# MLP down product of a streaming encoder: seven half-size products by Strassen's scheme, with the up product's output stored to DRAM

## The edit

The down product of each layer is done after the whole up product instead of in turn with it. The contraction is taken in pairs of 128-row tiles, the outputs in two halves of 512 features and the tokens in two halves of 528; seven products of half-size blocks (Strassen's scheme in Winograd's form) take the place of eight. For this VectorE forms four combinations of hidden blocks, and all eight blocks of a pair are stored to DRAM; of these, seven are read back for the down product, in 8 chunks of two pairs each. GpSimd forms four combinations of weight blocks and the low parts; ScalarE makes the high parts of weights and hidden blocks, VectorE the low parts of hidden blocks. A product tile is 528 columns wide and lies across two PSUM banks, 352 columns in the first and 176 in the second, so each weight block is used by a matmul of 352 and one of 176 columns; four such tiles rotate through the 8 banks. VectorE adds each to one of seven sums per output row; in the last chunk the order is by output row, and VectorE and GpSimd put the sums together. The norm after the first layer's MLP takes the rows in the new order.

The core of the diff (hunks and lines left out at each mark):

```diff
+NPAIRS = FF // 256
+NCHK = 8
+HN = NT // 2
+QN = HN // 2
+PT_L = 28 * NCHK
+BLK = [0, 2, 4, 5, 6, 7, 3]
+S_AT = {2: 0, 3: 1, 4: 2, 6: 3}
 TOPK = 256
...
+        def pair_banks(L, t):
+            b = 2 * ((0, 3, 1, 2), (2, 3, 1, 0))[L][t % 4]
+            return PS[:, b:b + 2, :].rearrange("p b n -> p (b n)")[:, 512 - CH:512 - CH + HN]
+        def down_tile(pe, L, t, q, m, dt=0):
+            pe.wait_ge(pt_free, PT_L * L + t - 3 + dt) if PT_L * L + t >= 4 else None
+            out = pair_banks(L, t)
+            for i in range(2):
+                for n, (a, b) in enumerate(((0, 0), (0, 1), (1, 0))):
+                    for c0, c1 in ((0, CH), (CH, HN)):
+                        mm = pe.matmul(out[:, c0:c1], w2[q][i][:, a, m * P:(m + 1) * P],
+                                       Bq[q][:, b, i, c0:c1], start=(i == 0 and n == 0),
+                                       stop=(i == 1 and n == 2))
+            mm.then_inc(pt_done, 1)
+        def pe_down(pe, L, j0):
+            evacuated(pe, j0 + 30)
+            def operands(c, q, d=0):
+                pe.wait_ge(wl_done, 14 * (NCHK * L + c) + 2 * q + 2 + d * 14)
+                pe.wait_ge(bl_done, 7 * (NCHK * L + c) + q + 1 + d * 7)
+            def chunk(c, d=0):
+                for q in range(7):
+                    operands(c, q, d)
+                    for m in range(4):
+                        if c == 0 and q == 0 and m == 2:
+                            evacuated(pe, j0 + 31)
+                        down_tile(pe, L, 28 * c + 4 * q + m, q, m, d * 28)
+            chunk(0)
+            with pe.Fori(0, 6) as i:
+                chunk(1, i)
+            for m in range(4):
+                for n, q in enumerate(LAST):
+                    if m == 0:
+                        operands(7, q)
+                    down_tile(pe, L, 196 + 7 * m + n, q, m)
+        LAST = [0, 1, 2, 3, 4, 5, 6]
...
+            def w_high(c, q, d=0):
+                K = NCHK * L + c
+                slot = (L + 0) % 2
+                for i in range(2):
+                    st = stage[:, (slot + i) % 2, :]
+                    if q in S_AT:
+                        act.wait_ge(s_rdy, 8 * K + 2 * S_AT[q] + i + 1 + d * 8)
+                    else:
+                        act.wait_ge(v_stage[i], 16 * (K + 1) + d * 16)
+                    x = {0: st[:, 0:512], 1: st[:, 1024:1536], 4: st[:, 512:1024], 5: st[:, 1536:2048]}.get(q, Sx[i][:, :])
+                    act.activation(w2[q][i][:, 0, :], x, ACT.Copy).then_inc(wh_done, 1)
+            def b_high(c, q, d=0):
+                act.wait_ge(b_ld[q], 16 * (NCHK * L + c + 1) + d * 16)
+                act.activation(Bq[q][:, 0, :, :], B_raw[q][:, :, :], ACT.Copy).then_inc(bh_done, 1)
+            def prepare(c, d=0, first=False):
+                for q in range(7):
+                    act.wait_ge(pt_done, PT_L * L + 28 * (c - 1) + 4 * q + 4 + d * 28)
+                    if q == 0 and not first:
+                        b_high(c - 1, 6, d)
+                    w_high(c, q, d)
+                    if q:
+                        b_high(c, q - 1, d)
...
+            def combine(i, d=0):
+                x = ob[i % 2]
+                n = 4 * (16 * L + i)
+                dve.wait_ge(s_done, 2 * (16 * L + i) + 2 + d * 2)
+                dve.tensor_tensor(x[:, 4, :], x[:, 1, :], x[:, 0, :], ALU.subtract).then_inc(t_done, 1)
+                dve.tensor_tensor(x[:, 6, :], x[:, 3, :], x[:, 1, :], ALU.subtract).then_inc(t_done, 1)
+                dve.wait_ge(t_done, n + 1 + d * 4)
+                dve.tensor_tensor(x[:, 5, :], x[:, 3, :], x[:, 4, :], ALU.subtract).then_inc(t_done, 1)
+                dve.wait_ge(t_done, n + 3 + d * 4)
+                dve.tensor_tensor(x[:, 7, :], x[:, 2, :], x[:, 5, :], ALU.subtract).then_inc(t_done, 1)
+            def up(i, d=0, stored=True):
+                if stored:
+                    dve.wait_ge(hid_st[i % 2], 16 * (8 * L + i // 2) + d * 8)
+                evacuate(i, 0, d)
+                evacuate(i, 1, d)
+                combine(i, d)
+            def b_low(n, d=0):
+                q = n % 7
+                n += 7 * NCHK * L
+                dve.wait_ge(bh_done, n + 1 + d * 7)
+                dve.tensor_tensor(Bq[q][:, 1, :, :], B_raw[q][:, :, :], Bq[q][:, 0, :, :].bitcast(F32),
+                                  ALU.subtract).then_inc(bl_done, 1)
+            def down(t, q, m, d=0, first=False):
+                dve.wait_ge(pt_done, PT_L * L + t + 1 + d * 28)
+                x, src = target(q, m), pair_banks(L, t)
+                if first and q not in TARGET:
+                    ins = dve.tensor_copy(x, src)
+                else:
+                    ins = dve.tensor_tensor(x, src, x, ALU.add)
+                ins.then_inc(pt_free, 1)
...
+            with dve.Fori(0, 6) as i:
+                for q in range(7):
+                    for m in range(4):
+                        down(28 + 4 * q + m, q, m, i)
+                    b_low(7 + q + 5, i)
...
+            def last(m, before=()):
+                t0 = 196 + 7 * m
+                own = PT_L * L + t0
+                a1, a5, a6 = (aux[:, m, x, :] for x in range(3))
+                x11, x12, x21, x22 = (xT[:, k + m, n:n + HN] for k in (0, 4) for n in (0, HN))
+                down(t0, 0, m)
+                down(t0 + 1, 1, m)
+                down(t0 + 2, 2, m)
+                down(t0 + 3, 3, m)
+                if m == 0:
+                    b_low(55)
+                dve.wait_ge(pt_free, own + 4)
+                ch.link(dve.tensor_tensor(a6, a6, a1, ALU.add))
+                down(t0 + 4, 4, m)
+                dve.wait_ge(pt_free, own + 5)
+                dve.tensor_tensor(x22, x22, a6, ALU.add).then_inc(cb_u, 1)
+                dve.wait_ge(cb_u, 4 * L + m + 1)
+                dve.tensor_tensor(x21, x21, x22, ALU.add).then_inc(cb_x, 1)
+                dve.wait_ge(cb_x, 4 * L + m + 1)
+                down(t0 + 5, 5, m)
+                dve.wait_ge(cb, 16 * L + 4 * m + 4)
+                down(t0 + 6, 6, m)
...
+            def ffn_units(L, u0, j0, wu, wd):
+                def store(i, d=0, o=0):
+                    sp_.wait_ge(t_done, 4 * (16 * L + i) + 4 + d * 4)
+                    sp_.dma_start(hid_rows[:, bass.ds(d + i, 1), :] if o else hid_rows[:, i:i + 1, :],
+                                  ob_row[i % 2][:, :, :]).then_inc(hid_st[i % 2], 16)
+                def down_weights(k, d=0):
+                    K, i = NCHK * L + k // 2, k % 2
+                    if k < 2:
+                        sp_.wait_ge(w_split, u0 + 15 + k)
+                    else:
+                        sp_.wait_ge(wl_done, 14 * (K - 1) + 13 + i + d * 14)
+                    src = wd[:, bass.ds(d * 4 + 2 * k, 2), :] if k >= 4 else wd[:, 2 * k:2 * k + 2, :]
+                    sp_.dma_start(stage_dn[(u0 + k) % 2], src).then_inc(v_stage[i], 16)
+                def hidden(c, q, d=0):
+                    src = hid_blk[:, BLK[q], bass.ds(d * 2 + 2 * c, 2), :] if c >= 2 else hid_blk[:, BLK[q], 2 * c:2 * c + 2, :]
+                    sp_.dma_start(B_raw[q][:, :, :], src).then_inc(b_ld[q], 16)
+                def chunk(c, d=0):
+                    down_weights(2 * c, d)
+                    down_weights(2 * c + 1, d)
+                    for q in range(7):
+                        sp_.wait_ge(pt_done, PT_L * L + 28 * (c - 1) + 4 * q + 4 + d * 28)
+                        hidden(c, q, d)
+                for n in range(4):
+                    weights(u0 + n, wu[:, :, n * 256:(n + 1) * 256])
+                with sp_.Fori(0, 6) as i:
+                    for n in range(2):
+                        store(n, i * 2, 1)
+                        weights(u0 + 4 + n, wu[:, :, bass.ds(i * 512 + (4 + n) * 256, 256)], du=i * 2)
+                store(12)
+                down_weights(0)
+                store(13)
+                down_weights(1)
+                sp_.wait_ge(hid_st[0], 16 * (8 * L + 1))
+                sp_.wait_ge(hid_st[1], 16 * (8 * L + 1))
+                hidden(0, 0)
+                hidden(0, 1)
+                store(14)
+                sp_.wait_ge(job_done, j0 + 32)
+                for q in range(2, 7):
+                    hidden(0, q)
+                store(15)
+                chunk(1)
+                with sp_.Fori(0, 6) as i:
+                    chunk(2, i)
...
+            def split_down(c, L, u0, d=0):
+                K = NCHK * L + c
+                st = [stage[:, (u0 + i) % 2, :] for i in range(2)]
+                for q in range(7):
+                    for i in range(2):
+                        a11, a21, a12, a22 = (st[i][:, 512 * x:512 * x + 512] for x in range(4))
+                        if q == 2:
+                            if c == 0 and i == 0:
+                                evacuated(pool, (J_F0, J_F1)[L] + 30)
+                                evacuated(pool, (J_F0, J_F1)[L] + 31)
+                            pool.wait_ge(v_stage[i], 16 * (K + 1) + d * 16)
```

(218 more changed lines are left out.)

64 lines of the change are left out of this document (28 added, 36 removed).

## What the kernel has to compute

```python
D_MODEL = 1024
D_FF = 4 * D_MODEL
def sq_relu_ffn(h, w1, w2):
    return jnp.square(jax.nn.relu(h @ w1)) @ w2
...
    for i in range(DEPTH):          # DEPTH = 2
        ...
        xp = xp + mp
        xs = xs + ms
        xp = xp + sq_relu_ffn(rms_norm(xp, norm_ffn_g[i]), w_ffn1[i], w_ffn2[i])
        xs = xs + sq_relu_ffn(rms_norm(xs, norm_ffn_g[i]), w_ffn1[i], w_ffn2[i])
```

## Baseline

| | before |
|---|---|
| median of 3 runs | 2593.98 us |
| profiled execution, span | 2593.0 us |
| PE busy | 2533.6 us (98%) |
| DVE busy | 1195.4 us (46%) |
| POOL busy | 1083.1 us (42%) |
| ACT busy | 600.5 us (23%) |
| chain that ended last, by engine | PE 91%, DVE 5% |
| granted TensorE clock from 1900 to 2500 us | 1.00 (2.4 GHz) |
| DMA, mean | 52 GB/s |

### Profiler output for the unedited kernel

The page is one execution under the profiler, slowest core; times in us unless marked ns, Lnnn a source line. Parts: engine busy times, 40 slices in busy tenths (PEclk is TensorE's granted clock), DMA queues, the critical chain, the costliest instruction groups (busy, mean ns, idle before and its releaser), DMA issues.

```text
span 2593.0 us, 38698 instructions
## 1 busy us (share of the span) xinstructions
PE 2533.6 (98%) x16459; PEld 2402.8 (93%) x16459; DVE 1195.4 (46%) x1596; ACT 600.5 (23%) x892; POOL 1083.1 (42%) x899
## 2 busy tenths in 40 slices
PE   8999999999999999999999999989999999999998
PEld 7999866999999999999978997679999999999998
DVE  4333389443333323333468888753433333433324
ACT  4200277221101011010238823641201101101010
POOL 4423256334443344433442424945344433444331
PEclk9999999999999999999999998999999999999999
DMA  6111210211111111111041111011111111111111
GB/s 219 34 49 35 84 49 2 84 49 50 49 33 48 49 49 48 33 49 49 21 145 33 34 50 54 2 75 43 49 49 49 32 49 49 49 49 32 49 33 67
DMA packets 93117, 134.17 MB, mean 52 GB/s; under 512 B 13214, under 2 KB 78838, under 8 KB 92503
## 3 DMA queue, kind: packets, MB, share of 16 engines
q1 hardware_dynamic: 90374, 115.40, 13.9%
q10 hardware_dynamic: 2640, 17.31, 1.7%
HBM read 113.16 MB, written 18.73 MB: 51 GB/s over the span
## 4 chain that ended last, share of the span: by engine, by line
PE 91%; DVE 5%; POOL 1%; ACT 1%; issue 1%; DMA 0%; SPq 0%; DVEq 0%; ACTq 0%
PE PS L247 80%; PE PS L906 1%; PE PS L967 1%; PE PS L1316 1%; PE PS L944 1%; PE PS L1345 1%; PE PS L1285 1%; POOL Lb L1680 1%; PE PS L589 1%; DVE Z L1581 0%; DVE score L1478 0%; PE PS L911 0%; POOL yc L1667 0%; PE PS L1167 0%; PE PS L613 0%
## 5 line engine op out<-in xcount | busy, mean ns | idle before, releaser
L1871 POOL TENSOR_TENSOR w_sp<-stage,ones 128x512 fp32r<-128x512 f32 x372 | 382.0, 1058 | 1342.9 <-PE PS L247 1287.0
L247 PE MATMUL PS<-h,w_sp 128*128 128x352 f32 (+1 forms) x5184 | 857.4, 325 | 13.1 <-DVE h L535 6.6
L247 PEld LDWEIGHTS PS<-h,w_sp 128*128 128x128 f32 (+1 forms) x5184 | 839.7, 188 | 20.0 <-issue 15.1
L247 PE MATMUL PS<-hid,w_sp 128*128 128x352 f32 x4608 | 749.0, 323 | 0.0
L247 PEld LDWEIGHTS PS<-hid,w_sp 128*128 128x128 f32 x4608 | 744.7, 188 | 0.0
L247 PE MATMUL PS<-hz,w_sp 128*128 128x352 f32 x3456 | 567.7, 323 | 0.0
L247 PEld LDWEIGHTS PS<-hz,w_sp 128*128 128x128 f32 x3456 | 558.7, 188 | 0.0
L1875 POOL TENSOR_TENSOR w_sp<-stage,w_sp 128x512 fp32r<-128x512 f32 x372 | 524.3, 1439 | 0.0
L338 DVE TENSOR_TENSOR xT<-PS,xT 128x1056 f32<-128x1056 f32 x248 | 311.4, 1256 | 345.7 <-PE PS L247 345.7
L304 ACT ACTIVATE rbuf<-rbuf 128x1056 f32<-128x1056 f32 x64 | 69.6, 1088 | 1234.3 <-DVE rbuf L328 1234.3
L328 DVE SCALAR_TENSOR_TENSOR rbuf<-PS,rstd 128x1056 f32<-128x1056 f32 x64 | 80.4, 1257 | 505.4 <-PE PS L247 505.4
(11 more groups left out here) (286 smaller groups left out, 1563.6 us busy)
## 6 DMA issues: line engine op xcount, KB each, us to landing
stage<-in_w_ffn SPq DMA_DIRECT2D x64, 1024.0 KB, 5.3
stage<-in_w_in_even SPq DMA_DIRECT2D x10, 1024.0 KB, 5.0
stage<-in_w_in_odd SPq DMA_DIRECT2D x9, 1024.0 KB, 5.1
x_spill<-xT ACTq DMA_DIRECT2D x2, 4224.0 KB, 13.1
xT<-x_spill ACTq DMA_DIRECT2D x2, 4224.0 KB, 12.5
xtok<-in_x_prompt SPq DMA_DIRECT2D x8, 512.0 KB, 8.9
stage<-in_w_out_even SPq DMA_DIRECT2D x4, 1024.0 KB, 9.2
stage<-in_w_out_odd SPq DMA_DIRECT2D x4, 1024.0 KB, 5.0
```

Of the source, the lines that this page charges most:

```text
L247: mm = pe.matmul(out[0:m, c, :], lhs, rhs(k, b)[:, c * CH:(c + 1) * CH], start=(i == 0 and n == 0), stop=(i == nk - 1 and n == 2))
L1871: pool.tensor_tensor(w_sp[:, s, 0, q:q + 512], stage[:, s, q:q + 512], ones[:, 0:1].to_broadcast([P, 512]), ALU.mult).then_inc(w_hi_done, 1)
```

## Forecast, written ahead of the run

The prediction took the kernel to be bound by TensorE, above all in the MLP. It summed 2594 us before, 13 us more for matmuls and 20 us for the seams to 2627 us, range 2598 to 2690.

## Measured

The kernel now needs 1.8% more time.

The changed kernel takes 2642.2 us (median of 4 runs, 2636.8 to 2642.74) against 2593.42 us (2592.67 to 2595.39): a ratio of 1.0182, with a 95% interval of 1.0167 to 1.0196. The span of the profiled execution grew from 2593.0 to 2641.0 us.

What follows compares the result with a forecast made beforehand.

Steps and rivals of the forecast that it cites:

- The first term: Matmuls of the down product: 2688 pairs at 162.5 + 121 ns sum to 762 us, 13 us more than before.
- the second: New exposed time at the seams of the down product: 10 us a layer, 20 us together.
- The floor of the short matmul: Down product: the 176-column matmul costs about 121 ns, set by its weight load, not 89 ns.
- The strongest way to the other side: Down product: weight load hides under both pieces' mean, short matmul 89 ns, about 2541 us; faster by over 0.2% given 0.13.
- the other rival: Down product: a short piece streams at half rate, some 162 ns, time near 2735 us; no chance of its own given.
- The other work stays hidden: Per down product of a chunk, TensorE's 6.8 us covers VectorE's about 4.3 us and GpSimd's at most some 6 us.
- The edges: Reloading and splitting the first two chunks' operands, and last combinations before the next norm, expose 10 us a layer.

## Review

### Why the prediction was right in direction and range, and 15 us short

The prediction was 2627 us, range 2598 to 2690; 2642.2 us were measured. Its sum was 13 us more for the matmuls and 20 us for the edges of the product; the runs show 9 us less for the matmuls and some 57 us for the edges. The first term was 22 us too high and the second 37 us too low, so that the sum came within 15 us is in part luck. The direction does not hang on it: with the measured 9 us less and the forecast 20 us for the edges, the sum would still be slower, about 2605 us.

The main cause of the outcome is that the eighth of the columns saved by the scheme is eaten by weight loads, so that nothing pays for the new edges. Cutting 528 columns into 352 + 176 leaves a short matmul that costs about 112 ns where its columns alone are 73 ns; the load of its 128-column weight block sets that time. With the same tiles cut 264 + 264 and nothing else changed, the kernel took 2573.5 us, 69 us less than the changed kernel and 0.8% less than before. With the weight blocks cut to 64 columns and the pieces left at 352 + 176 (which leaves half the output rows out, an effect that was not tried apart), a pair took 240 ns instead of 273 and the kernel 2569.6 us in one run; one weight load took 136 ns from start to end instead of 192.

- **The floor of the short matmul** was taken as 121 ns from eight 128-column matmuls of the attention and from matmuls of 8 columns that cost 112 ns. The mechanism was right. The size was a little off: a pair takes 272.7 ns in the middle of the product, so the short piece costs 112 ns if the long one keeps its 161. The 121 ns came of taking one latency off the time of eight matmuls. The same rows held the better number: eight took 1.11 us and four 0.66 us, a difference of 112 ns for each of four, as for the 8-column ones. In its sum the prediction also used 162.5 ns for the long one, from busy time over count; in a stretch without gaps it is 161.0. Together this turned a gain of 9 us into a forecast loss of 13, and the 9 ns of the floor are 24 us of it. The Trainium skill, page TensorE: Matmul & The Clock Gate, section LDWEIGHTS, gives a load's nanoseconds as its columns over 1.2; by that an estimate for 128 columns is 107 ns. The measured 112 ns agrees to within 5 ns.
- **The strongest way to the other side**, a weight load that hides under the mean of both pieces, with 2541 us, did not happen: in the full product a pair took 272.7 ns where by that rival's figures, 162.5 + 89, it would have been about 251. Nor did the other rival, a half rate for short pieces (some 162 ns, 2735 us): with narrow weights a pair with the same short pieces took 240 ns, 20 ns more than its columns at 2.4 GHz.
- **"The other work stays hidden"** was right for the middle of the product: there TensorE is busy for 260 of 260 us while VectorE works 155 and GpSimd 195 of them. The up product, with its store to DRAM, keeps its pace too, 160.6 ns a matmul.
- **The edges** are the term that was mis-sized: 10 us a layer was forecast. TensorE's idle time rose by 42.7 us over the whole span, nearly all of it at the product's edges in the two layers, and the product's matmuls were busy for 747.3 us where the pace of its middle gives 733.0, some 14 us more; behind a wait of 10.4 us 48 matmuls took 8.9 us instead of 6.5, at a granted clock of 0.74, that is, part of that time was spent at 1.2 GHz. The 9 us gained, the 42.7 us idle and the 14 us make the 48 us. What the forecast missed is, for 22 us, the order of two queues. VectorE's list has low parts of the second chunk ahead of evacuations of the first; moving them back took 13.3 us off. GpSimd's list has an 11 us weight split ahead of a combination that VectorE waits for; moving that behind took off 8.7 us more. The rest of the 37 us was not taken apart by a run. The Trainium skill, page TensorE: Matmul & The Clock Gate, section Architectural detail: the array is 16× 32×32, not 1× 128×128, calls VectorE's queue strictly first in, first out. The trace agrees: it shows VectorE standing 6.6 us at one low part with finished tiles waiting behind it.
- **What is left.** With both queues put right the kernel still takes 2620.15 us, 26 us more than before. Of its span of 2618.8 us TensorE is idle for 80.4 us, 21 us more than before, mostly in waits of up to 4 us in the first two chunks and at the combinations, and 5 us are more busy time. That the waits in the second chunk come from GpSimd's rate is argued from the trace, where ScalarE in the changed kernel stood 4.1 us for a weight combination of GpSimd's, and was not tried. Nor was the even cut of 264 + 264 tried together with the two queues put right.

### What to carry to other kernels

A scheme that saves columns has to keep every piece long enough to cover its own weight load: here 176 columns, 73 ns, cost 112 ns, while 264 columns, 110 ns, cost 121. Count matmuls at the larger of the two times, and cut evenly before counting the savings. Where two stages that used to alternate become one after the other, write down what stands in each engine's queue between the last tile of one chunk and the first operand of the next; an operand's preparation placed one or two products too early held up evacuations and then TensorE here, for 10.4 us in the first layer and 8.8 us in the second. Such a gap can cost more than its length: behind the 10.4 us the next 48 matmuls, at a granted clock of 0.74, took 2.4 us longer than at the usual pace.

### What the runs showed of the hardware that was not expected

A VectorE subtraction of two SBUF operands depends on what GpSimd does at that time. In the changed kernel the same 528-column operation took 0.70 us at 931.75 us, where it started just ahead of a subtraction of GpSimd's, and 1.79 us right after, with GpSimd under way; the additions at line 468, which read one operand from PSUM, stayed near 0.7 us. The Trainium skill, page SBUF — State Buffer, section Who interferes with whom, says that such a VectorE instruction contends with a GpSimd instruction that reads SBUF; these rows agree, 1.79 against 0.70 us.

```profile
931.75 0.70 DVE L439 TENSOR_TENSOR ob<-ob 128x528 f32<-128x528 f32 x1
931.79 3.52 POOL L2147 TENSOR_TENSOR w<-Sx,w 128x512 fp32r<-128x512 f32 x2
...
932.37 1.79 DVE L440 TENSOR_TENSOR ob<-ob 128x528 f32<-128x528 f32 x1
```

The overhead of a matmul over its columns is not one number: 14 ns for 352 columns with 128-column weights (161.0 against 146.7), 11 ns for 264 (121.1 against 110), and, as a mean over pieces of 352 and 176, 10 ns a matmul with 64-column weights. What sets it is open.
